# Another order of the mixer's steps, and the row sums of the exponentials in two sets

**Profiler page.** How to read it: one execution, slowest core, us unless ns; L and a number is a source line. 1 busy time by engine, 2 the same in 40 slices (tenths; PEclk the granted TensorE clock), 3 DMA queues, 4 the chain that set the end, 5 groups by cost and what they waited for, 6 DMA issues and landing times.

```text
span 1156.4 us, 23439 instructions
## 1 busy us (share of the span) xinstructions
PE 1112.8 (96%) x9394; PEld 914.6 (79%) x9394; DVE 864.6 (75%) x1132; ACT 636.6 (55%) x1199; POOL 446.1 (39%) x449
## 2 busy tenths in 40 slices
PE   5999999999999999999998999999999999999997
PEld 5878879878887878878775887788888777788886
DVE  6798976656668785768655758989999999755755
ACT  7544233457565546464555754466666667545543
POOL 2477346323022131120214025768878888100000
PEclk9999999999999999999999999999999999999999
DMA  8335110500000000000114344233343434875771
GB/s 261 92 113 172 76 45 19 133 24 23 2 22 23 2 23 13 12 2 3 38 38 164 128 145 124 60 99 120 121 134 110 128 109 128 313 280 180 273 281 73
DMA packets 111858, 118.76 MB, mean 103 GB/s; under 512 B 16276, under 2 KB 90248, under 8 KB 111752
## 3 DMA queue, kind: packets, MB, share of 16 engines
q1 hardware_dynamic: 110312, 112.03, 30.7%
q10 hardware_dynamic: 1440, 5.24, 1.1%
HBM read 94.68 MB, written 22.54 MB: 101 GB/s over the span
## 4 chain that ended last, share of the span: by engine, by line
PE 64%; DVE 7%; POOL 4%; issue 3%; ACT 2%; DMA 0%; DVEq 0%; ACTq 0%; POOLq 0%
PE psum L2407 13%; PE psum L2195 13%; PE psum L1456 8%; PE psum L1636 4%; PE psum L1652 4%; PE psum L1703 4%; POOL slab_q L2019 3%; PE psum L1818 2%; PE psum L1617 2%; PE psum L2201 2%; PE psum L1449 1%; DVE arena L2103 1%; PE psum L1537 1%; PE psum L1401 1%; PE psum L1519 1%
## 5 line engine op out<-in xcount | busy, mean ns | idle before, releaser
L2019 POOL TENSOR_TENSOR slab_q<-arena,slab_p 128x512 fp32r<-128x512 f32 x127 | 207.9, 1665 | 45.6 <-ACT slab_p L2012 45.6
L1456 PE MATMUL psum<-arena 64*64 64x64 f32 x3072 | 110.8, 221 | 2.7 <-DVE arena L1232 1.5
L2407 PE MATMUL psum<-dn_p,ap_p 128*128 128x512 f32 x352 | 110.3, 393 | 2.7 <-DVE arena L2103 1.4
L1456 PEld LDWEIGHTS psum<-arena 64*64 64x64 f32 x3072 | 97.5, 134 | 17.9 <-issue 6.8
L2407 PE MATMUL psum<-dn_q,ap_q 128*128 128x512 f32 x352 | 109.8, 391 | 0.0
L2195 PE MATMUL psum<-t_p,slab_p 128*128 128x512 f32 x272 | 106.3, 391 | 1.2 <-ACT arena L2076 0.8
L2195 PE MATMUL psum<-t_q,slab_q 128*128 128x512 f32 x272 | 106.0, 390 | 0.0
L2012 ACT ACTIVATE slab_p<-arena 128x512 fp32r<-128x512 f32 x127 | 78.2, 627 | 38.5 <-PE psum L2195 13.8
L1136 ACT ACTIVATE arena<-psum 128x384 f32<-128x384 f32 x132 | 60.4, 489 | 62.7 <-PE psum L1636 62.0
L2233 DVE TENSOR_TENSOR dn_q<-arena,dn_p 128x1024 fp32r<-128x1024 f32 x41 | 50.2, 1225 | 56.3 <-ACT dn_p L2223 56.2
L1340 DVE TENSOR_REDUCE arena<-psum 128x1 f32<-128x640 f32 (+7 forms) x96 | 66.9, 705 | 32.0 <-PE psum L1621 30.3
(11 more groups left out here) (326 smaller groups left out, 2724.6 us busy)
## 6 DMA issues: line engine op xcount, KB each, us to landing
arena<-in_ffn_w_up SPq DMA_DIRECT2D x44, 512.0 KB, 5.1
arena<-in_ffn_w_down SPq DMA_DIRECT2D x44, 512.0 KB, 4.3
arena<-in_w_in SPq DMA_DIRECT2D x20, 512.0 KB, 3.7
act_mid<-arena SPq DMA_DIRECT2D x18, 512.0 KB, 2.6
arena<-act_mid SPq DMA_DIRECT2D x36, 256.0 KB, 5.4
arena<-in_x SPq DMA_DIRECT2D x16, 512.0 KB, 5.2
qkv_mid<-arena ACTq DMA_DIRECT2D x9, 512.0 KB
arena<-qkv_mid SPq DMA_DIRECT2D x8, 576.0 KB, 4.2
```

What stands on the lines that cost most here:

```text
L1456: ins = pe.matmul(out[rows, h * CH:(h + 1) * CH], lhs[rows, h], rhs[rows, h], start=start, stop=True, skip_group_check=True)
L2019: pool.tensor_tensor(slab_q[n % RING], part_source(i, j), slab_p[n % RING], ALU.subtract).then_inc(late("up_lo")[0], 1)
L2407: ins = pe.matmul(dn_ps[t % HT][:, n * 512:(n + 1) * 512], x[:, tok], w[:, n * 512:(n + 1) * 512], start=first and x is ap_p[s], stop=True ...
```

**Starting point.**

- median of 3 runs (lowest to highest): 1159.69 us (1157.41 to 1160.1)
- the profiled execution's own time / its span: 1158.16 / 1156.4 us
- TensorE matmul (PE) busy over the span: 1112.8 us, 96%
- TensorE weight load (PEld) busy: 914.6 us, 79%
- VectorE (DVE) busy: 864.6 us, 75%
- ScalarE (ACT) busy: 636.6 us, 55%
- GpSimd (POOL) busy: 446.1 us, 39%
- mean granted TensorE clock: 0.995

**Reference program.**

```python
def gated_deltanet(...):                 # 6 heads of 64, chunks of 64 tokens
    kk = einsum('bhnid,bhnjd->bhnij', k, k)
    lower = where(tri_strict, beta * kk * decay, 0)
    sol = triangular_solve(eye + lower, rhs)          # "prepare": independent per chunk
    def step(state, inp):                             # "scan": chunk after chunk
        v_new = u_c - w_c @ state
        o = (q_c * exp(g_c)) @ state + qk_c @ v_new
        state = state * exp(g_last) + (k_c * exp(g_last - g_c)).T @ v_new
    ...
def native_sparse_attention(...):
    def block(qi, q_b, g_b):                          # 8 blocks of 128 queries
        p_c = masked_softmax(q_b @ kc.T * scale)      # compressed keys; o_c
        idx = top_k(imp, 8)                           # blocks of 64 keys
        p_s = masked_softmax(q_b @ k_g.T * scale)     # chosen blocks; o_s
        p_w = masked_softmax(q_b @ k_b.T * scale)     # window of 512; o_w
        return g0 * o_c + g1 * o_s + g2 * o_w
    ...
mix = concatenate([o_a, o_b, o_c]) @ w_out
x = x + rms_norm(mix)
x = x + rms_norm(conv_gated_mlp(rms_norm(x)))
```

**Modification.** The string has the same 935 steps with each thread in its own order, merged otherwise. Neighbours in the string are of different threads at 790 places in place of 676. The sums of the exponentials have a set for even and one for odd tiles, so that the exponentials of the next tile can be written before the sums of this one are read. No product, no copy and no wait is added or removed.

```diff
 ORDER = (
-    "giigsggiisggiisgsssgssssgsstssgvsvssssggtssssggstssgvsrsgvsgosoogstssvggvvsvsgsstsstsggsosssvvvgstsg"
...
-    "rvttccggvrrvvttsgccvvttgsrgccvvttsgsvvrtgvstocsgrvtgsgcvsggsvtctsggsvvgttsvggsosgcsvvtostggsvvttsggv"
-    "vscgostggsscsosgrrvvcsttggvvrrsttgrsvvrttscggvvrstvtgccssgcvvcrsrgcttsggvvttggcsvtvvsggocvssgtstggcc"
...
+    "giigsggiisggiisgsssgssssgsstssgsssstsggssvsggssvsstgrvssvgsgosoogsstvsgvgsssvssgvtsggtsssogvvv"
...
+    "vgscsttggvvsvtgstggssogvvsosttcggvvgsstgsvvtsstgcoggscsosrcgvvttsrsvggtsvgrrtvtvrgcsgvvtssvrtt"
+    "rcgvcscsgcvtgrrctgvgvtcgstvstgvsvscggotvscgsggcvtstgvgocgtggvvvgtstvgtscgvvttgsmcsvoggtvgsovto"
...
 )
...
-        nmx, psums, coef = small([2]), small([2 * NH]), small([NH])
+        nmx, psums, coef = small([2]), small([4 * NH]), small([NH])
...
+        p_row = lambda t, kind: NH * (2 * (t % 2) + kind)
...
                 act.activation(probs(u), s_psum(u, n), ACT.Exp,
-                               bias=nmx[:, u % 2:u % 2 + 1], accum_out=psums[:, NH * kind + h:NH * kind + h + 1]).then_inc(sem("n_exp"), 1)
+                               bias=nmx[:, u % 2:u % 2 + 1], accum_out=psums[:, p_row(t, kind) + h:p_row(t, kind) + h + 1]).then_inc(sem("n_exp"), 1)
...
-                then(v.reciprocal(coef, psums[:, NH * kind:NH * kind + NH]))
+                then(v.reciprocal(coef, psums[:, p_row(t, kind):p_row(t, kind) + NH]))
```

More of the change, by code:

```diff
@@ L241 @@
 ORDER = (
[L242 to L247, removed]
-    "rvttccggvrrvvttsgccvvttgsrgccvvttsgsvvrtgvstocsgrvtgsgcvsggsvtctsggsvvgttsvggsosgcsvvtostggsvvttsggv"
-    "vscgostggsscsosgrrvvcsttggvvrrsttgrsvvrttscggvvrstvtgccssgcvvcrsrgcttsggvvttggcsvtvvsggocvssgtstggcc"
-    "gvvsggttggvvgvotcssvggttcgvcvttsoggvmsvgtvstooggscvcccvgttsgsvvtctgvtwsvtslcvptccvvtcvwtlcvtcvctwlvc"
-    "tvtpccvtcvcmvvpwwllopppppwloppmwlwl"
+    "giigsggiisggiisgsssgssssgsstssgsssstsggssvsggssvsstgrvssvgsgosoogsstvsgvgsssvssgvtsggtsssogvvv"
+    "sstsgssstorgsvvsvsosssgocsgosgccgtscgtgsscssvvsvgttssgcsgcssssvvvgttgcgvstsggosvscvgsttvggsvtv"
+    "stsgssosrgvsvsgtsgosooggvvctgsctvvgcsssgstssgvtgvtvvgsssvtgtcsggsovtcgsvsvrgvgtstsgvgocsgvcgct"
+    "tsgsogvvvtgctsgoocsgccvggstscvsgsgctgcsgsgsrvrtvvrsgrtsgvtsrgvcvsgtgcvscrtggrctrscvgvsvrttgccg"
+    "sogvgsvstscgstvsvsgctgvvcctsogsssggtsovgssgsgtssgcsgvvvsgosgtogrsgrvsrtgsgcvsgtgtcsgrgvstgrvrt"
+    "rgcgssvcvgcrgvttsgrsvtggsgvsvtggcgsvggcocgvtsctsgvcvgttgvvtsgsoctvgvcstsgcogvvgstccgvttggsvctg"
+    "vsvggsostcsgsgosgsggvsgtvsggrvtgrvrttsgrscvgvrvtstgvvgcctgtvrscctgvtrcsvvsgvtcssorgrvstgtvsgcg"
+    "vgscsttggvvsvtgstggssogvvsosttcggvvgsstgsvvtsstgcoggscsosrcgvvttsrsvggtsvgrrtvtvrgcsgvvtssvrtt"
+    "rcgvcscsgcvtgrrctgvgvtcgstvstgvsvscggotvscgsggcvtstgvgocgtggvvvgtstvgtscgvvttgsmcsvoggtvgsovto"
+    "ggscvgvctgctcsvvtscgvwttlssvtcvtccvlvtwwcvtvcptcvcvttcvtcvclwtcvcmvlpvplowplpwppmllpwwopp"
 )
```

**After the run.** Slower: a run takes 0.84% more time than it did.

The changed kernel takes 1168.22 us (median of 4 runs, 1167.53 to 1170.97) against 1159.22 us in the runs beside it: 9.0 us slower, ratio 1.0084 with a 95% interval of 1.0072 to 1.0097.

A forecast was written before the change was run, and what follows sets the result against it. TensorE was taken to set the mixer's pace; about half of 10.7 us idle plus 1 to 2 us of hidden waits, about 6.5 us, reaching the end, gave 1153 us, 1142 to 1164 us 8 times in 10.

The forecast's parts named there:

- TensorE sets the pace in the mixer, and the only time to win is its idle time: Mixer, 228 to 585 us: TensorE busy 414.26 of 425 us read, idle 10.7 us; no matmul added or removed.
- The idle time before the transposes and value products that has no releaser is a cost of beginning a step, which any order pays: Mixer weight loads: 9.7 us before transposes and 3.1 us before value products, read as unaffected by the order.
- Separating steps of one thread more often helps, as VectorE's part then runs beside other work: Mixer: VectorE's part of a DeltaNet level was to run while TensorE does some attention work; source of the expected gain.
- About half of the 10.7 us of visible idle time, and 1 to 2 us of hidden waits, would be won, 6.5 us in all: Mixer: TensorE's idle time, plus 5.7 us of inverse weight-load waits ending with VectorE work; gain about 6.5 us.
- The second set of sums takes no time: Mixer: the second set of sums was to cost nothing and only loosen the order.
- The way to the other side: Mixer: bunched VectorE work loses 1.7 us in four more stretches, making 1166 us; slower given 0.17.

**Why the prediction was wrong.**

**The main cause of the measured outcome: the new order makes TensorE change the shape of its matmuls more often, at 61 more places (403 instead of 342 by its matmul records), and each change costs some 0.1 to 0.16 us.** Shape means the part of the array that a matmul takes: quarters (64*64) for the DeltaNet's products, halves (128*64) for the attention's value products, the whole (128*128) for transposes and scores. The kernel went from 1159.22 to 1168.22 us. Adding 64 such changes to the old order, by a matmul of one column over the whole array in place of one in a quarter, with no step moved, took it from 1160.82 to 1167.85 us, 0.11 us each. At that price the 61 of the new order are 6.7 us of the 9.0; at the prices read from its own trace (0.11 us for the quarter steps, 0.14 for value products, 0.16 for transposes), all of it. What the other 2.3 us are, if the lower price holds, is open between a higher price in its mix of shapes and small waits that the busy time hides. The value products made in the shape of the whole array bear the cause out from the other side: the two orders then differ by 20 changes and by 2.1 us of busy time, instead of 61 changes and 10.1 us.

- *TensorE sets the pace in the mixer, and the only time to win is its idle time.* The first half held: the page after has the same 96%. The second half is the step that failed. TensorE's busy time was not fixed by the matmuls: it grew by 10.1 us (1112.8 to 1122.9) with the same 9394 records, while idle stayed, 43.6 and 44.0 us. The order decides about time inside "busy" too, which the prediction put at nothing.
- *The idle time before the transposes and value products that has no releaser is a cost of beginning a step, which any order pays.* Wrong, and the root of the miss. It is paid where the step before has another shape: in the stretch of 228 to 585 us all 86 such breaks before transposes, value products and the inverse's quarter products stood at a change of shape, and 116 of 117 in the changed kernel. Before the value products it grew from 3.1 to 6.3 us, before the quarter products from 6.4 to 9.1. With the value products put in the shape of the whole array, what remained before them over the whole mixer was 1.0 us under the old order and 1.5 us under the new, where the kernel before had 4.5 us and the changed kernel 8.0 us.
- *Separating steps of one thread more often helps, as VectorE's part then runs beside other work.* It is this that cost the time. The threads are nearly the shapes: g (the DeltaNet's chunks) is mostly quarters, v (the value products) halves, s and t (scores, transposes) the whole array. Where the old order has pairs "gg", "vv", "tt", the shape stays. Neighbours in the string of different threads, 791 in place of 677 (one more in each than stated with the change), I had read as gain only.
- *About half of the 10.7 us of visible idle time, and 1 to 2 us of hidden waits, would be won, 6.5 us in all.* Not won, as far as the profile shows: idle is nearly the same over the whole span, and in 150 to 575 us it is 11.8 us instead of 10.7 (425 less the 413.16 us busy).
- *The second set of sums takes no time.* Held: with it and a small matmul added in each of 32 steps, the old order took 1160.82 us beside 1159.97 us, ratio 1.0006 (0.9996 to 1.0015).
- *The way to the other side: VectorE's work bunched, so that TensorE waits in more stretches, 1166 us.* The time came near that, by another mechanism. Such waits are real: the old order with neighbouring steps swapped, none moved by more than three places, took 1183.11 us beside 1160.13 us, and 9.7 us of that is more idle time (its 61 more changes of shape are in it too). But the changed kernel had no more visible waits than the kernel before.

**What to carry to other kernels.**

Where one stage mixes matmuls of different shapes (64*64, 128*64, 128*128 in the rows), group steps of one shape as far as their data allow, and put a price on each change of shape, here some 0.1 to 0.16 us, beside the waits in any model that looks for an order. Before taking "busy" as fixed, compare how long the same step takes behind a step of its own shape and behind another: start-to-start times show what busy shares hide. Small local rules did not suffice to judge an order here either; two sets of swaps that had seemed harmless brought 9.7 and 11.6 us of idle time.

**What the runs showed of the hardware that I had not expected.**

- A matmul of one column over the whole array, between quarter products, adds 0.24 us in the step read; the same in a quarter nothing that can be measured (32 of them and the second set of sums: 1160.82 beside 1159.97 us).
- Nearly all of this loss is counted as matmul busy time (6.4 of 6.5 us between the two profiled executions), since the modelled durations of neighbouring matmuls overlap the gap. The idle time "issue" of the weight loads shows a part of it. The Trainium skill, in Perfetto Trace Analysis under Tensor Engine Instruction, says that a matmul's end is estimated by the profiler and not observed. The trace agrees: the value products last 325 to 378 ns, with a median of 326 ns, in the kernel before and in the changed one alike, while the busy time of the same 9394 matmuls grew by 10.1 us.
- Making the value products one matmul over the whole array instead of two side by side (the values of half of the tokens are left out) took away 98 changes of shape but only 5.1 us (1160.13 to 1155.05 us), where 98 x 0.11 would give 11 us. In the profiled executions TensorE's busy time fell by 8.6 us (1112.8 to 1104.2), 0.09 us for each change, and its idle time grew from 43.6 to 47.4 us. So the form itself took back little, and new waits 3.8 us.
